# Seven-product FFN tiles: Q1 subtracted from Q6 in PSUM, products and their S sums reordered, the negated high parts made earlier, half-wise weight waits

### What does this kernel compute?

```python
def swiglu_ffn(h, w_in, w_out):
    gu = h @ w_in
    g, u = jnp.split(gu, 2, axis=-1)
    return (jax.nn.silu(g) * u) @ w_out

x = x + 0.5 * swiglu_ffn(rms_norm(x, ffn1_norm), ffn1_w_in, ffn1_w_out)
# ... attention and a recurrent branch, both added to x ...
x = x + 0.5 * swiglu_ffn(rms_norm(x, ffn2_norm), ffn2_w_in, ffn2_w_out)
```

### Which lines change?

The order of the S sums becomes S2, S1, S3, S4 at products 0, 2, 4, 5; the plain blocks take products 1, 3 and 6. VectorE used to make two side results in SBUF (Q1 - Q6 and a sum with Q1) and to subtract Q1 from the later half of the up part at the end. Now ScalarE copies one more bank (three instead of two), VectorE subtracts the first copy from the first product in place in its bank (`take_u2`), and TensorE adds the remaining products on top; the later half of the up part goes from the bank into the product directly, and so the product is made in two halves. `minus_highs` of a tile moves one tile step ahead: behind the silu of the step before, rather than behind the first copy. The three S sums of the tile after next are spread over the step instead of standing together. A plain tile's TensorE work waits for the first half of its weights and then, half the gate part later, for the second half.

```diff
-        MOVING = (T2, B11, T1, T3, B21, B22, T4)
+        MOVING = (T2, B11, T1, B21, T3, B22, T4)
...
-        S_OPS = (0, 2, 3, 5)
+        S2, S1, S3, S4 = S_OPS = (0, 2, 4, 5)
...
# ScalarE
             def copies(c, n):
                 w = wino_of(c)
-                act.wait_ge(op_done, 6 * w + n + 1)
-                act.activation((q6_copy, q1_copy)[n](c), part_bank(c, 1 - n), ACT.Copy).then_inc(copied, 1)
+                if n == 1:
+                    act.wait_ge(u2_made, w + 1)
+                else:
+                    act.wait_ge(op_done, 6 * w + (2, 0, 3)[n])
+                if w >= 2:
+                    act.wait_ge(*((u2_made, w - 1), (gate_summed, w - 1), (up_taken, w - 1))[n])
+                act.activation(q_copy(c, n), part_bank(c, n), ACT.Copy).then_inc(copied, 1)
...
                 if k == 3:
                     silu(f, c)
-                    s_highs(first_wino, 5, c)
+                    s_highs(first_wino, S4, c)
+                    minus_highs(first_wino + 1)
             def wino_step(f, c):
                 following = kind(c + 1)
-                copies(c, 0)
-                if following == "W":
-                    minus_highs(c + 1)
-                else:
-                    highs(c + 1, OUT_COLS[c - C_FFN[f] >= IN_AT[1]])
-                copies(c, 1)
                 if kind(c - 1) != "O":
                     act_highs(f, c - 1)
                 if following == "W":
-                    s_highs(c + 1, 0)
+                    s_highs(c + 1, S2)
+                copies(c, 0)
+                copies(c, 1)
+                copies(c, 2)
+                if following == "W":
+                    s_highs(c + 1, S1)
                     a_highs(c + 1)
-                    for op in S_OPS[1:]:
-                        s_highs(c + 1, op)
+                    s_highs(c + 1, S3)
+                    s_highs(c + 1, S4)
+                else:
+                    highs(c + 1, OUT_COLS[c - C_FFN[f] >= IN_AT[1]])
                 silu(f, c)
+                if kind(c + 2) == "W":
+                    minus_highs(c + 2)
                 if following == "O":
                     act_highs(f, c)
...
# VectorE
-            def take_q6(c):
-            def take_q5(c):
-            def up_later(c):
+            def take_u2(c):
+                w = wino_of(c)
+                dve.wait_ge(copied, 3 * w + 1)
+                dve.tensor_tensor(part_bank(c, 1), part_bank(c, 1), q_copy(c, 0), ALU.subtract).then_inc(u2_made, 1)
...
             def product(f, c):
                 dve.wait_ge(silu_made, FT * f + tile_of(c - C_FFN[f]) + 1)
                 if kind(c) == "W":
-                    dve.wait_ge(post, 5 * wino_of(c) + 5)
-                    up = both(up_s, c)
+                    dve.wait_ge(up_taken, wino_of(c) + 1)
+                    dve.tensor_tensor(half(up_s, c, 0), half(up_s, c, 0), half(gate_s, c, 0), ALU.mult)
+                    dve.wait_ge(chunk_used, USED(c))
+                    dve.tensor_tensor(half(up_s, c, 1), part_bank(c, 1), half(gate_s, c, 1), ALU.mult).then_inc(prod_made, 1)
...
             def wino_step(f, c):
                 following = kind(c + 1)
                 if following == "W":
                     s4(c + 1)
-                take_q6(c)
-                take_q5(c)
                 if kind(c - 1) != "O":
                     act_lows(f, c - 1)
                 if following == "W":
-                    s_lows(c + 1, 0)
+                    s_lows(c + 1, S2)
+                take_u2(c)
+                if following == "W":
+                    s_lows(c + 1, S1)
+                else:
+                    lows(c + 1, OUT_COLS[c - C_FFN[f] >= IN_AT[1]])
+                gate_later(c)
+                if kind(c + 2) == "W":
+                    s1(c + 2)
                 up_earlier(c)
                 if following == "W":
-                    s_lows(c + 1, 2)
-                    s_lows(c + 1, 3)
-                else:
-                    lows(c + 1, OUT_COLS[c - C_FFN[f] >= IN_AT[1]])
-                if kind(c + 2) == "W":
-                    s123(c + 2)
-                gate_later(c)
+                    s_lows(c + 1, S3)
                 gate_earlier(c)
                 if following == "W":
-                    s_lows(c + 1, 5)
-                up_later(c)
+                    s_lows(c + 1, S4)
                 product(f, c)
+                if kind(c + 2) == "W":
+                    s3(c + 2)
+                    s2(c + 2)
...
# TensorE
             def plain(f, c, meanwhile=None):
+                pe.wait_ge(low_made, lows_through(c) - 1)
+                in_tile(f, c, 0, range(KT // 2))
                 pe.wait_ge(low_made, lows_through(c))
+                in_tile(f, c, 0, range(KT // 2, KT - 2))
...
-                    if op in (3, 4):
-                        pe.wait_ge(copied, count(i, 4, 2 * w + op - 2))
-                    if op in (5, 6):
-                        pe.wait_ge(post, count(i, 10, 5 * w + op - 4))
-                    dst = part_bank(c, (1, 0, 2, 1, 0, 2, 1)[op])
+                    if op in (3, 4, 5):
+                        pe.wait_ge(copied, count(i, 6, 3 * w + op - 2))
+                    if op == 6:
+                        pe.wait_ge(up_taken, count(i, 2, w + 1))
+                    dst = part_bank(c, (1, 0, 2, 0, 1, 2, 1)[op])
```

More of the change, by code:

```diff
@@ L265, in build @@
         s_high, s_low = sem("s_high"), sem("s_low")
-        op_done, copied, post, t_made = sem("op_done"), sem("copied"), sem("post"), sem("t_made")
+        op_done, copied, u2_made, gate_summed, up_taken = (sem(n) for n in ("op_done", "copied", "u2_made", "gate_summed", "up_taken"))
         t_base, t_step, t_sums, t_high, t_low = (sem(n) for n in ("t_base", "t_step", "t_sums", "t_high", "t_low"))
@@ L308, in build @@
         B12, B11, B22, B21, T1, T2, T3, T4 = range(8)
-        MOVING = (T2, B11, T1, T3, B21, B22, T4)
+        MOVING = (T2, B11, T1, B21, T3, B22, T4)
         def s_place(op, s):
-            at = {1: s * SLOT, 4: s * SLOT + BLOCK, 6: s * SLOT + 2 * BLOCK, 0: A_COLS, 5: SLOT + A_COLS, 2: 0, 3: BLOCK}[op]
-            return (ws_hi, ws_lo, at) if op in (2, 3) else (w_hi, w_lo, at)
+            at = {1: s * SLOT, 3: s * SLOT + BLOCK, 6: s * SLOT + 2 * BLOCK, 0: A_COLS, 5: SLOT + A_COLS, 2: 0, 4: BLOCK}[op]
+            return (ws_hi, ws_lo, at) if op in (2, 4) else (w_hi, w_lo, at)
         def s_parts(op):
@@ L318, in s_parts @@
             return hi[:, at:at + BLOCK], lo[:, at:at + BLOCK]
-        S_OPS = (0, 2, 3, 5)
+        S2, S1, S3, S4 = S_OPS = (0, 2, 4, 5)
         def s_sum(op):
-            n = {2: 0, 0: 1, 3: 2, 5: 3}[op]
+            n = S_OPS.index(op)
             return sums[:, n * BLOCK:(n + 1) * BLOCK]
@@ L330, in build, with q_copy @@
         q_parts = [[region(f"q_part{m}{n}", [P, HALF], F32, tile_at((T_HI_AT, T_LO_AT)[m]) + T_SHIFT + n * 4 * KB2) for n in range(4)] for m in range(2)]
[L332 to L342, removed]
+        def q_copy(c, n):
+            return q_parts[n // 2][n % 2 * 2 + c % 2][:, :]
         def t_block(p, n):
@@ L536, in s_highs @@
                 w = wino_of(c)
-                act.wait_ge(*{2: (s13_made, 2 * w + 1), 0: (s2_made, w + 1), 3: (s13_made, 2 * w + 2), 5: (s4_made, w + 1)}[op])
+                act.wait_ge(*{S1: (s13_made, 2 * w + 1), S2: (s2_made, w + 1), S3: (s13_made, 2 * w + 2), S4: (s4_made, w + 1)}[op])
                 if last_user is not None:
@@ L592, in plain_step @@
                     silu(f, c)
-                    s_highs(first_wino, 0, c)
+                    s_highs(first_wino, S2, c)
                     act_highs(f, c)
-                    s_highs(first_wino, 2)
-                    s_highs(first_wino, 3)
+                    s_highs(first_wino, S1)
+                    s_highs(first_wino, S3)
                     a_highs(first_wino)
@@ L898, in t_lows, with s1, s3 @@
                                   t_hi[:, at + HALF:at + 4 * HALF].bitcast(F32), ALU.subtract).then_inc(t_low, 1)
-            def s123(c):
+            def s1(c):
+                w = wino_of(c)
+                dve.wait_ge(raw_landed[c % 2], 16 * (c // 2 + 1))
+                if w:
+                    dve.wait_ge(s_low, 4 * w - 2)
+                dve.tensor_tensor(s_sum(S1), raw_block(c, 3), raw_block(c, 2), ALU.add).then_inc(s13_made, 1)
+            def s3(c):
                 w = wino_of(c)
@@ L905, in s123, with s2 @@
                     dve.wait_ge(s_low, 4 * w - 1)
-                dve.tensor_tensor(s_sum(2), raw_block(c, 3), raw_block(c, 2), ALU.add).then_inc(s13_made, 1)
-                dve.tensor_tensor(s_sum(3), raw_block(c, 0), raw_block(c, 3), ALU.add).then_inc(s13_made, 1)
+                dve.tensor_tensor(s_sum(S3), raw_block(c, 0), raw_block(c, 3), ALU.add).then_inc(s13_made, 1)
+            def s2(c):
+                w = wino_of(c)
                 dve.wait_ge(s13_made, 2 * w + 1)
@@ L911, in s123 @@
                     dve.wait_ge(s_low, 4 * w - 3)
```

(56 more changed lines are left out.)

### What did one profiled run look like?

How to read it: one execution, slowest core, us unless ns; L and a number is a source line. 1 busy time by engine, 2 the same in 40 slices (tenths; PEclk the granted TensorE clock), 3 DMA queues, 4 the chain that set the end, 5 groups by cost and what they waited for, 6 DMA issues and landing times.

```text
span 905.7 us, 14480 instructions
## 1 busy us (share of the span) xinstructions
PE 890.1 (98%) x5450; PEld 788.1 (87%) x5450; DVE 665.7 (74%) x1195; ACT 472.2 (52%) x802; POOL 34.0 (4%) x61
## 2 busy tenths in 40 slices
PE   8999999999999999999998999999999999999998
PEld 7899988999999888777875778889988899999886
DVE  6998764788886667765879777698753688888442
ACT  7667531576664424466647655475721566664220
POOL 0001000010000000000000000000000000100000
PEclk9999999999999999999999999999999999999999
DMA  7366533767674234221221021266622666675330
GB/s 260 113 162 169 127 113 106 195 179 184 171 196 136 84 116 155 101 75 66 93 94 47 1 94 47 93 162 170 169 87 98 183 178 184 187 180 153 108 127 35
DMA packets 21500, 117.69 MB, mean 130 GB/s; under 512 B 2640, under 2 KB 2768, under 8 KB 14160
## 3 DMA queue, kind: packets, MB, share of 16 engines
q1 hardware_dynamic: 16128, 88.32, 28.3%
q0 software_dynamic: 5328, 28.84, 16.0%
HBM read 86.74 MB, written 2.10 MB: 98 GB/s over the span
## 4 chain that ended last, share of the span: by engine, by line
PE 89%; DVE 4%; ACT 3%; DMA 2%; issue 2%; SPq 0%; DVEq 0%; ACTq 0%
PE bank L1413 29%; PE bank L1415 28%; PE bank L1414 28%; DMA w_lo<-raw 1%; PE bank L1654 1%; PE bank L1631 1%; PE bank L1597 1%; DVE ws_lo L924 1%; DMA x<-xT_dram 1%; ACT w_hi L532 1%; ACT w_lo L526 0%; PE bank L1644 0%; DVE t_lo L863 0%; PE bank L1571 0%; DVE sums L912 0%
## 5 line engine op out<-in xcount | busy, mean ns | idle before, releaser
L1413 PE MATMUL bank<-t_hi,w_hi 128*128 128x256 f32 (+1 forms) x848 | 253.3, 299 | 2.6 <-DMA w_lo<-raw 1.6
L1415 PE MATMUL bank<-t_hi,w_lo 128*128 128x256 f32 (+1 forms) x848 | 251.3, 296 | 0.0
L1414 PE MATMUL bank<-t_lo,w_hi 128*128 128x256 f32 (+1 forms) x848 | 251.0, 296 | 0.0
L1413 PEld LDWEIGHTS bank<-t_hi,w_hi 128*128 128x128 f32 x848 | 159.1, 188 | 9.7 <-DMA w_lo<-raw 1.5
L506 ACT ACTIVATE w_hi<-raw 128x1024 fp32r<-128x1024 f32 (+2 forms) x106 | 89.0, 888 | 149.9 <-PE bank L1415 149.9
L1414 PEld LDWEIGHTS bank<-t_lo,w_hi 128*128 128x128 f32 x848 | 159.0, 188 | 5.9 <-issue 0.5
L1415 PEld LDWEIGHTS bank<-t_hi,w_lo 128*128 128x128 f32 x848 | 159.2, 188 | 5.2
L1415 PE MATMUL bank<-act_hi,w_lo 128*128 128x512 f32 x352 | 137.0, 389 | 0.0
L1413 PE MATMUL bank<-act_hi,w_hi 128*128 128x512 f32 x352 | 137.0, 389 | 0.0
L1414 PE MATMUL bank<-act_lo,w_hi 128*128 128x512 f32 x352 | 137.0, 389 | 0.0
L851 DVE TENSOR_TENSOR w_lo<-raw,w_hi 128x1024 fp32r<-128x1024 f32 (+2 forms) x106 | 103.5, 1018 | 10.9 <-ACT w_hi L506 10.4
(11 more groups left out here) (216 smaller groups left out, 1546.6 us busy)
## 6 DMA issues: line engine op xcount, KB each, us to landing
raw<-w_in_dram SPq DMA_DIRECT2D x43, 1024.0 KB, 4.8
w_lo<-raw POOLq DMA_DIRECT2D x36, 768.0 KB, 5.8
raw<-w_out1b_dram SPq DMA_DIRECT2D x8, 768.0 KB, 4.4
raw<-w_qkv_dram SPq DMA_DIRECT2D x6, 1024.0 KB, 4.8
raw<-w_out2b_dram SPq DMA_DIRECT2D x8, 768.0 KB, 4.4
raw<-w_out1a_dram SPq DMA_DIRECT2D x8, 640.0 KB, 3.9
raw<-w_out2a_dram SPq DMA_DIRECT2D x8, 640.0 KB, 3.8
raw<-w_rnn_dram SPq DMA_DIRECT2D x4, 1024.0 KB, 4.8
```

The lines of the kernel that those rows point to most:

```text
L1413: pe.matmul(dst, s_hi, m_hi, start=first, stop=False, skip_group_check=added)
L1414: pe.matmul(dst, s_hi, m_lo, start=False, stop=False, skip_group_check=added)
L1415: return pe.matmul(dst, s_lo, m_hi, start=False, stop=last, skip_group_check=added)
```

### What were the times without the change?

| what | value |
|---|---|
| median of three runs | 908.49 us |
| the profiled execution: its own time / its span in the trace | 907.7 us / 905.7 us |
| PE busy | 890.1 us (98%), 5450 matmuls |
| PEld (weight loads) busy | 788.1 us (87%) |
| DVE busy | 665.7 us (74%) |
| ACT busy | 472.2 us (52%) |
| granted TensorE clock, mean | 0.998 |

### What did the forecast say?

TensorE was taken to bound the kernel with its work unchanged, so only 2.6 us of waits could be won. The sum was 908.5 - 1.5 - 1.0 + 0.8 = 906.8 us, range 905.4 to 911.0.

### What happened to the run time?

New time over old: 1.0052, so slower.

The changed kernel took 911.85 us (median of seven runs, 910.30 to 913.94) against 908.34 us before: a ratio of 1.0052 (95% interval 1.0042 to 1.0063), slower. The ratio is not the plain quotient of the two medians, which is 1.0039. The profiled execution took 913.76 us, with a span of 912.0 us, so it lies 1.9 us above the median.

What follows compares the result with a forecast made beforehand.

Steps and rivals of the forecast that it cites:

- The stall of the first tile: First seven-product tile of each FFN: three S sums precede VectorE's new subtraction, so TensorE waits about 0.4 us, twice.
- The steady tiles keep pace: Steady tiles: VectorE's step, estimated at 9.7 us, stays just under TensorE's 9.90 us, so they win nothing.
- The strongest way to the other side: Steady tiles: round trip lengthens VectorE's step, about 30 of 36 tiles cost 0.2 us each, 912.8 us (slower: 0.22).
- The earlier negated copy: At TensorE's wait for the DMA finishing the low parts: starts over 1 us sooner, wins 1.5 of 1.6 us.
- The wait for a plain tile's weights by halves: At TensorE's wait for the low parts of a plain tile: waiting half-wise removes the 1.0 us.

### Why was the prediction wrong?

The forecast was 906.8 us with a range up to 911.0, and faster as the likeliest; the kernel took 911.85 us against 908.34 us, slower by 0.52%. The main cause is the first seven-product tile of each of the four groups: TensorE waited there for ScalarE's copies out of PSUM, 2.40, 1.20, 2.16 and 1.20 us, 6.96 us in the trace. With ScalarE's first copy and VectorE's subtraction in the bank moved to the head of those four tiles alone, the loss was gone (907.18 us, 0.9994 of the kernel before); with either move alone it stayed (1.0060 and 1.0071).

- **The stall of the first tile: the step that failed.** The prediction saw that VectorE makes three sums ahead of the new subtraction there, and put 0.4 us on it, twice, without adding up the queue. It missed two things. ScalarE's own first copy stands behind the high part of S2, so the same sums hold up product 3 as well as product 4, one product earlier. And the tiles behind the output chunks have the same order, with the update of x and three sums ahead of the subtraction: four places, not two. The wait that it did price was too small as well: with ScalarE's copy alone moved, so that product 3 ran on time, TensorE waited 2.07 us ahead of product 4 in FFN 1's first such tile. 0.8 us was forecast, 6.96 us measured.
- **The steady tiles keep pace: right.** The prediction laid VectorE's new step end to end at 9.7 us, below TensorE's 9.90 us. VectorE's step measured 9.90 us, TensorE's pace, where it had been 10.06 us, so it isn't longer than TensorE's; the 9.7 us itself doesn't show. In the steady tiles of FFN 1's second group TensorE falls back no further behind the kernel before: the same matmul starts 2.99 us later at their beginning and 2.98 us later near their end.
- **The strongest way to the other side: its time was near, its cause wrong.** It had the new round trip between VectorE and ScalarE make about 30 steady tiles 0.2 us longer each, 912.8 us in all. That the time came out within 1 us of this is luck: the loss sits in four tiles, not in 30.
- **The earlier negated copy: right, and worth more.** About 1.5 us was forecast of the 1.6 us that TensorE had waited for the DMA that finishes the low parts. By starts of the same matmul TensorE won 0.55 us in FFN 1's second seven-product tile and 1.69 us in FFN 2's, 2.24 us together. Part of that may be room that the stall just before had made, but in the kernel with both moves it is 0.6 and 1.7 to 1.9 us as well.
- **The wait for a plain tile's weights by halves: half given back.** It did start the second plain tile 1.2 us earlier, where 1.0 us was forecast. But 4 us later TensorE ran into the next wait, for the sum of squares (0.5 us in the list of waits), and what stayed was 0.5 us (0.3 us in the three kernels with one or both moves). Nobody had waited there before, so it was in no list.
- **A term that wasn't in the sum: the clock.** Behind the stall of FFN 2's first seven-product tile some 16 of TensorE's matmuls ran at half rate. That cost 1.61 us in the profiled execution (see the last section).

By starts of the same matmul the profiled execution adds up so: +6.96 for the first tiles, +1.61 for the clock, -2.24 for the DMA, -0.5 for the halves, and +0.48 in the rest, 6.31 us. The medians differ by only 3.5 us, and the ratio of 1.0052 stands for 4.7 us; how much of the difference between one run and the next is the clock's is not shown. The loss itself isn't the clock's alone: among runs with the same mean granted clock of 0.996 the changed kernel took 910.30 to 913.94 us, and with both moves 906.15 to 908.24 us.

### What carries over to other kernels?

When a step that another engine needs is moved within an in-order engine, walk through the boundary iterations too (the first tile behind another stage), not only the steady one: there the steps that it now stands behind are the late ones. Where a hand-over goes over two engines, each engine's queue has to let it through; moving one of the two just moves the wait. And a wait that a change removes counts only up to the next wait behind it, which no list of waits shows as long as it is hidden.

### What did the runs show of the hardware?

In this case a stall of under 2 us cost most of its length again. In the changed kernel TensorE stood still for 1.88 us ahead of FFN 2's first product 3, and then ran a few matmuls at full rate and some 16 at half of it. Stretches of TensorE there (length in us, busy us, matmuls, granted clock as a share of 2.4 GHz, DMA share, GB/s):

```profile
610.00:611.40 1.40, 0.00 (x0) 1.00 0.35 70
611.50:615.50 4.00, 4.00 (x21) 0.59 0.85 167
612.30:615.60 3.30, 3.30 (x18) 0.50 0.79 156
615.50:620.00 4.50, 4.50 (x40) 0.98 0.63 222
```

Single matmuls of the 256-column form, from the timeline, go from 0.12 us start to start to 0.21 us and back:

```profile
612.07 0.28 PE L1421 MATMUL bank<-t_lo,w_hi 128*128 128x256 f32 x1
612.19 0.35 PE L1422 MATMUL bank<-t_hi,w_lo 128*128 128x256 f32 x1
612.34 0.42 PE L1420 MATMUL bank<-t_hi,w_hi 128*128 128x256 f32 x1
612.55 0.41 PE L1421 MATMUL bank<-t_lo,w_hi 128*128 128x256 f32 x1
...
615.54 0.34 PE L1420 MATMUL bank<-t_hi,ws_hi 128*128 128x256 f32 x1
615.72 0.28 PE L1421 MATMUL bank<-t_lo,ws_hi 128*128 128x256 f32 x1
```

A granted clock of 0.50 is the 1.2 GHz level; in the steady tiles, at 1.00, a matmul of this form takes 0.118 us start to start (9.89 us over 84).

The Trainium skill ("TensorE: Matmul & The Clock Gate", Wait — 56ns, not 53.3ns?) puts back-to-back matmuls start to start at the columns over 1.2 GHz when the array is cold; worked out from that rule for 256 columns, 213 ns is an estimate, and the trace's 0.21 us agrees. For the warm array an estimate by its rule is 109 ns, where this trace has 118 ns, with a weight load to every matmul, and the measurement decides.

The drop doesn't follow each stall. In the changed kernel and the two with one move alone it came within 1.5 us of the end of each of four stalls, of 1.88 us (twice), 2.06 and 2.07 us. The two stalls of 1.71 us in FFN 1, in the changed kernel and in the one with VectorE's subtraction moved alone, left the clock at 1.00 from 57 to 64 us, and so did the shorter ones in the first tiles behind the output chunks. These are too few to tell what decides. In the profiled execution of the kernel with both moves, which has no stall over 0.4 us in these tiles, the same stretches show 1.00. The clock also falls in the mixer, and not alike in each execution: over the 14 us from 478 us it was 0.88 before and with both moves, 0.76 in the changed kernel and 1.00 with either move alone.
